# Fifteen projections of a mixer as three one-pass products of split operands

## The edit

Fifteen pieces (F1 to F4, lat0, lat1, F5 to F8, vo0 to vo3, g00) are split into a part rounded to fp32r and the rest: `w = high + low`, and so is `xnT`. Each product becomes three, high by high, high by low and low by high, in fp32r, summed in the same bank. ScalarE writes the high part into one of the three ring buffers that the first mixer left free, VectorE the rest into the piece's own buffer. VectorE does it between the taps of the convolution, from the eighth piece on after a fixed number of taps. `junk` moves to memory of its own.

```diff
@@ -258,14 +258,20 @@
         w0 += TT * CH * CV
         qkT = cols(work, w0, 2 * CH, S)
         qk_sq = cols(work, w0, TT, 2 * CH, CQK)
-        junk = work[:, w0:w0 + CQR]
+        x1_high, x1_low = (cols(work_r, w0 + KD * S * i, KD, S) for i in range(2))
         warg = [work[:, w0 + 768 * i:w0 + 768 * (i + 1)] for i in range(2)]
         h_t = cols(work, w0 + 1536, TT, AH, AD)
         w0 += 2 * CH * S
         rows = {r: work[0:64, w0 + S * i:w0 + S * (i + 1)] for i, r in enumerate((0, 1, 3, 4, 5))}
         rows[2] = rows[0]
         w0 += 5 * S
+        junk = work[:, w0:w0 + CQR]
+        w0 += CQR
         assert w0 <= WORK, w0
+
+        by_parts = [f"F{i}" for i in range(1, 5)] + [f"lat{i}" for i in range(2)]
+        by_parts += [f"F{i}" for i in range(5, 9)] + [f"vo{i}" for i in range(4)] + ["g00"]
+        part_high = [ring_r[MIX1_SLOTS + i].ap() for i in range(3)]
 
         def branch_gate(i, j):
             return ring[MIX1_SLOTS + i].ap()[:, 512 * j:512 * (j + 1)]
@@ -428,24 +434,38 @@
                     last = pe.transpose(ps[0:m, i * n:(i + 1) * n], src, ident[0:n, 0:n])
                 complete(last, name)
 
+            def parts_of(name):
+
+                whole = piece(name)
+                if name not in by_parts:
+                    return [(cols(whole, 0, KD, S), xnT)]
+                i = by_parts.index(name)
+                pe.wait_ge(sem("mix_rest"), i + 1)
+                high, low = cols(part_high[i % 3], 0, KD, S), cols(ring_r[slot_of(len(order) - 1)].ap(), 0, KD, S)
+                return [(high, x1_high), (high, x1_low), (low, x1_high)]
+
             def token_major(name, width):
 
-                w = cols(piece(name), 0, KD, S)
+                terms = parts_of(name)
                 ps = fill(name)
                 for t in range(TT):
                     for k in range(KD):
-                        last = pe.matmul(ps[:, t * S:t * S + width], xnT[:, k, t * P:(t + 1) * P],
-                                         w[:, k, 0:width], start=(k == 0), stop=(k == KD - 1))
+                        for i, (w, x) in enumerate(terms):
+                            last = pe.matmul(ps[:, t * S:t * S + width], x[:, k, t * P:(t + 1) * P],
+                                             w[:, k, 0:width], start=(k == 0 and i == 0),
+                                             stop=(k == KD - 1 and i == len(terms) - 1))
                 release(last, name)
 
             def feature_major(name, blocks=2):
 
-                w = cols(piece(name), 0, KD, S)
+                terms = parts_of(name)
                 ps = fill(name)
                 for b in range(blocks):
                     for k in range(KD):
-                        last = pe.matmul(ps[:, b * S:(b + 1) * S], w[:, k, b * P:(b + 1) * P],
-                                         xnT[:, k, :], start=(k == 0), stop=(k == KD - 1))
+                        for i, (w, x) in enumerate(terms):
+                            last = pe.matmul(ps[:, b * S:(b + 1) * S], w[:, k, b * P:(b + 1) * P], x[:, k, :],
+                                             start=(k == 0 and i == 0),
+                                             stop=(k == KD - 1 and i == len(terms) - 1))
                 release(last, name)
 
             def half_of(name, b):
@@ -566,6 +586,7 @@
                                      start=(k == 0), stop=(k == KD - 1))
             release(last, "gates_a")
             pe.wait_ge(sem("c_ready"), 2)
+            pe.wait_ge(sem("x1_low"), 1)
             for i in range(1, 5):
                 feature_major(f"F{i}")
                 if i % 2 == 0:
@@ -1206,18 +1227,34 @@
             square_sums(1)
             act.preload_act_table_set("sigmoid_and_others")
             act.activation(cact, V("c"), ACT.Sigmoid).then_inc(sem("c_sig"), 1)
+
+            def mix_high(i):
+
+                if i < len(by_parts):
+                    n = order.index(by_parts[i])
+                    act.wait_ge(landed[slot_of(n)], 16 * landings(n))
+                    if i >= 3:
+                        act.wait_ge(piece_used, order.index(by_parts[i - 3]) + 1)
+                    act.activation(part_high[i % 3], ring[slot_of(n)].ap(), ACT.Copy).then_inc(sem("mix_high"), 1)
+
+            act.wait_ge(sem("xnT_ready"), 4)
+            act.activation(x1_high, xnT, ACT.Copy).then_inc(sem("x1_high"), 1)
+            for i in range(3):
+                mix_high(i)
             for j in range(4):
                 act.wait_ge(*full(f"F{j + 1}"))
                 act.activation(sig_u[:, j, :], held(f"F{j + 1}")[:, S:2 * S],
                                ACT.Sigmoid).then_inc(sem("glu_gate"), 1)
+                mix_high(3 + j)
                 if j % 2:
                     read_parts(j // 2)
-            act.wait_ge(sem("xnT_ready"), 4)
             for i, n in enumerate((256, 256, 160)):
 
                 act.wait_ge(*full(f"lat{i}"))
                 act.activation(c_t[:, :, 256 * i:256 * i + n], cols(held(f"lat{i}"), 0, TT, S)[:, :, 0:n],
                                ACT.Copy).then_inc(emptied(f"lat{i}"), 1)
+                if i < 2:
+                    mix_high(7 + i)
                 if i == 0:
                     read_modulation(0)
                 if i == 1:
@@ -1233,6 +1270,7 @@
                 act.wait_ge(*full(f"F{h + 5}"))
                 act.activation(fqk[:, 2 * h:2 * h + 2, :], cols(held(f"F{h + 5}"), 0, 2, S),
                                ACT.Copy).then_inc(emptied(f"F{h + 5}"), 1)
+                mix_high(9 + h)
                 if h == 1:
                     read_modulation(1)
                 elif h < 3:
@@ -1243,6 +1281,7 @@
                     ins = act.activation(v_ext[:, t, 2 * i:2 * i + 2, 0:AD],
                                          cols(held(f"vo{i}"), t * S, 2, AD), ACT.Copy)
                 ins.then_inc(emptied(f"vo{i}"), 1)
+                mix_high(13 + i)
                 if i == 0:
                     read_parts(5)
                 else:
@@ -1722,7 +1761,17 @@
             tt(cact, cact, V("c"), ALU.mult).then_inc(sem("c_ready"), 1)
             by_32 = ident.rearrange("p (a b) -> p a b", b=32)[:, :, 0]
             dve.tensor_reduce(quarters, by_32, AX.X, ALU.add).then_inc(sem("c_ready"), 1)
-
+            dve.wait_ge(sem("x1_high"), 1)
+            tt(x1_low, xnT, x1_high, ALU.subtract).then_inc(sem("x1_low"), 1)
+
+            def mix_rest(i):
+
+                n = order.index(by_parts[i])
+                dve.wait_ge(sem("mix_high"), i + 1)
+                tt(ring_r[slot_of(n)].ap(), ring[slot_of(n)].ap(), part_high[i % 3],
+                   ALU.subtract).then_inc(sem("mix_rest"), 1)
+
+            mix_rest(0)
 
             dve.wait_ge(*full("gates_a"))
             ga = held("gates_a")
@@ -1732,14 +1781,19 @@
             stt(rows[4], rows[1], -1.0, rows[1], ALU.mult, ALU.max).then_inc(sem("forget_abs"), 1)
 
 
+            mix_rest(1)
+            mix_rest(2)
             for j in range(4):
                 dve.wait_ge(sem("glu_gate"), j + 1)
                 steps.link(tt(u_pad[:, j, BK // 2:BK // 2 + S], held(f"F{j + 1}")[:, 0:S],
                               sig_u[:, j, :], ALU.mult))
                 dve.nop().then_inc(emptied(f"F{j + 1}"), 1)
+                mix_rest(3 + j)
             taps = [0] * 4
-            for k in range(BK):
-                for j in range(4):
+
+            def convolve_taps(first, last):
+
+                for k, j in ((i // 4, i % 4) for i in range(first, last)):
                     tap = V("conv_w", 31 * j + k, 31 * j + k + 1)
                     if k == 0:
                         ins = ts(uc[:, j, :], u_pad[:, j, 0:S], tap, V("conv_b", j, j + 1), ALU.mult, ALU.add)
@@ -1747,9 +1801,15 @@
                         steps.settle(taps[j])
                         ins = stt(uc[:, j, :], u_pad[:, j, k:k + S], tap, uc[:, j, :], ALU.mult, ALU.add)
                     taps[j] = steps.mark(ins)
+
+            until = [14, 40] + [40 + 12 * i for i in range(1, 7)]
+            for i, (first, last) in enumerate(zip([0] + until, until)):
+                convolve_taps(first, last)
+                mix_rest(7 + i)
+            assert 7 + len(until) == len(by_parts)
+            convolve_taps(until[-1], 4 * BK)
             steps.settle()
             dve.nop().then_inc(sem("conv_done"), 1)
-
 
             for t in range(TT):
                 for name, a, n, gain in ((f"cqT{t}", 0, 3, V("cq_g")), (f"ckvT{t}", 3, 2, V("ckv_g"))):
```

## What the kernel has to compute

```python
xn = _rmsnorm(x, norm_g)
z = xn @ w_in
a_q, a_k, a_v, a_o, a_g, b_glu, c_q, c_kv, c_kr, gts = jnp.split(z, IN_OFFSETS, axis=-1)
...
u_a, u_g = jnp.split(b_glu, 2, axis=-1)
u = u_a * jax.nn.sigmoid(u_g)
u = lax.conv_general_dilated(u, conv_w[:, None, :], ...) + conv_b     # 31 taps, 512 channels
u = jax.nn.silu(_layernorm(u, conv_ln_g, conv_ln_b))
...
qh = (_rmsnorm(c_q, cq_norm_g) @ w_uq).reshape(B, S, C_HEADS, C_QK_DIM)
kv = (_rmsnorm(c_kv, ckv_norm_g) @ w_ukv).reshape(B, S, C_HEADS, C_NOPE + C_VDIM)
...
merged = g[..., 0, :] * y_a + g[..., 1, :] * y_b + g[..., 2, :] * y_c
return merged @ w_out
```

## Where the time went without the edit

| | before |
|---|---|
| time, median of 3 | 1965.38 us (1964.47 to 1973.73) |
| the profiled execution: its time, its span | 1967.18 us, 1965.4 us |
| TensorE products busy | 1801.3 us, 92% |
| VectorE, ScalarE busy | 475.4 us (24%), 293.7 us (15%) |
| TensorE products in the 150 us from 0 / of them after 25 us | 133.1 us / 125.0 of 125 |
| `feature_major` products (L447), the first 330 us | 448 records, 98.8 us |
| `token_major` products (L437), the first 330 us | 224 records, 47.5 us |
| convolution taps on VectorE (L1748) | 120 records, 47.6 us, 476 ns each |
| DMA queue of the stream, share of 16 engines | 76.1% |
| chain that ended last | PE 73%, DMA 17%, DVE 5%, ACT 3% |

### One profiled run, no edit

How to read it: one execution, slowest core, us unless ns; L and a number is a source line. 1 busy time by engine, 2 the same in 40 slices (tenths; PEclk the granted TensorE clock), 3 DMA queues, 4 the chain that set the end, 5 groups by cost and what they waited for, 6 DMA issues and landing times.

```text
span 1965.4 us, 24496 instructions
## 1 busy us (share of the span) xinstructions
PE 1801.3 (92%) x9002; PEld 905.0 (46%) x9002; DVE 475.4 (24%) x1096; ACT 293.7 (15%) x624; POOL 27.5 (1%) x37
## 2 busy tenths in 40 slices
PE   6999998878889999999988999987889999999996
PEld 5887877432222222222222278877444444444442
DVE  1814353120000000000000014834352222222222
ACT  1113411010000000000000022152211222112222
POOL 0000000000000000000000000011000000000000
PEclk9999999889999999999999999988899999999998
DMA  8665224549999999999999963200089999999995
GB/s 341 272 246 205 86 86 153 190 190 422 421 421 422 422 422 422 422 422 422 422 421 421 421 246 132 108 1 1 11 346 386 418 413 411 412 410 416 412 412 226
DMA packets 84179, 610.76 MB, mean 311 GB/s; under 512 B 9328, under 2 KB 9328, under 8 KB 10096
## 3 DMA queue, kind: packets, MB, share of 16 engines
q1 hardware_dynamic: 83936, 608.91, 76.1%
q10 hardware_dynamic: 144, 0.52, 0.1%
HBM read 702.72 MB, written 1.05 MB: 358 GB/s over the span
## 4 chain that ended last, share of the span: by engine, by line
PE 73%; DMA 17%; DVE 5%; ACT 3%; issue 1%; SPq 0%; DVEq 0%; ACTq 0%
PE bank L782 17%; DMA piece<-stream 16%; PE bank L1096 11%; PE bank L447 8%; PE bank L1107 6%; PE bank L437 4%; PE bank L1073 4%; PE bank L480 3%; PE bank L1122 3%; PE bank L697 2%; PE bank L759 2%; PE bank L456 2%; PE bank L428 1%; PE bank L807 1%; PE bank L541 1%
## 5 line engine op out<-in xcount | busy, mean ns | idle before, releaser
L759 PE MATMUL bank<-piece,work 128*32 128x512 f32 x1536 | 312.2, 598 | 48.6 <-DMA piece<-stream 45.7
L782 PE MATMUL bank<-piece,work 128*32 128x512 f32 x768 | 332.2, 592 | 10.8 <-DMA piece<-stream 10.1
L1096 PE MATMUL bank<-piece,work 128*32 128x512 f32 (+1 forms) x1536 | 226.6, 594 | 0.9 <-issue 0.9
L782 PEld LDWEIGHTS bank<-piece,work 128*32 128x32 f32 x768 | 83.1, 110 | 258.9 <-issue 258.0
L759 PEld LDWEIGHTS bank<-piece,work 128*32 128x32 f32 x1536 | 72.5, 109 | 261.1 <-issue 132.2
L447 PE MATMUL bank<-xnT,piece 128*128 128x256 f32 x768 | 169.0, 380 | 0.0
L447 PEld LDWEIGHTS bank<-xnT,piece 128*128 128x128 f32 x768 | 144.9, 190 | 21.2 <-issue 2.0
L1096 PEld LDWEIGHTS bank<-piece,work 128*32 128x32 f32 (+1 forms) x1536 | 67.4, 119 | 142.4 <-issue 141.1
L1107 PE MATMUL bank<-piece,work 128*32 128x512 f32 (+1 forms) x768 | 125.0, 609 | 6.4 <-DVE work_r L2419 3.4
L2010 DVE COPY work<-bank 128x384 f32<-128x384 f32 x16 | 8.9, 557 | 368.2 <-PE bank L770 368.2
L1423 ACT ACTIVATE work<-bank 96x512 f32<-96x512 f32 x16 | 9.5, 592 | 588.5 <-PE bank L759 588.5
(11 more groups left out here) (379 smaller groups left out, 1535.7 us busy)
## 6 DMA issues: line engine op xcount, KB each, us to landing
piece<-stream SPq DMA_DIRECT2D x379, 1024.0 KB
piece<-experts SPq DMA_DIRECT2D x288, 1024.0 KB
cst<-const_pack SPq DMA_DIRECT2D x1, 1105.0 KB, 7.1
x_t<-x SPq DMA_DIRECT2D x1, 1024.0 KB, 5.0
result<-xn_t SPq DMA_DIRECT2D x2, 512.0 KB, 2.7
vec<-vec_pack SPq DMA_DIRECT2D x1, 598.5 KB, 8.1
gmod<-final_w ACTq DMA_DIRECT2D x1, 512.0 KB, 3.5
```

What stands on the lines that cost most here:

```text
L759: last = pe.matmul(bank[2 * m + i % 2][CAP * t:CAP * (t + 1), :], xe[i % 2][:, k, :], w[:, c, :], start=(k == 0), stop=(k == KD - 1))
L782: last = pe.matmul(bank[4 + half][CAP * j:CAP * (j + 1), :], hid1T[j % 2][:, f % 4, f // 4, :], w[:, ff, half * 512:(half + 1) * 512], sta ...
L1096: last = pe.matmul(H_BANK[width * i:width * (i + 1), :], xg2[g // 2 % 2][:, k, c:c + width], w[i][:, kk, :], start=(k == 0), stop=(k == KD ...
```

## Measured

The kernel now needs 0.99% less time.

The kernel takes 1948.5 us (1946.9 to 1952.1, 4 runs) against 1966.6 us before (1964.5 to 1973.7, 4 runs): ratio 0.9901, 95% interval 0.9881 to 0.9921. That is 18 us less, outside the range that was given (1951.5 to 1961) and 1.9 times the 9.6 us that were forecast.

The account below looks back on a forecast made before the run. TensorE alone was taken to set the pace up to about 158 us. Fifteen projections give 9.7 to 10.5 us back, less perhaps half a microsecond: 1965.4 - 9.6, 1955.8 us; range 1951.5 to 1961.

Parts of the forecast that it names:

- the price of a one-pass product: Split projections: 131 to 133 ns each by the last stage's gather, 48 take 6.3 to 6.4 us, 0.65 to 0.7 less.
- TensorE was the bound up to 158 us: Up to about 158 us: TensorE alone sets the pace, its products following one another without a gap.
- the room that was counted: Splitting: about 1.9 us of ScalarE and 2.3 of VectorE a piece, against a piece every 7 to 8 us.
- The rival that long runs show the 188 ns of a load: Long runs: at 188 ns a load, a piece takes 9.0 us, 2.0 more, kernel 1995 us; slower given 0.10.
- No wait at the start: Start: parts of x and first piece ready at about 27.0 us, before the gate product ends at 27.6.
- nothing behind is paced by a clock of its own: After the projections: attention and expert stream follow, so the gain reaches the end, less perhaps half a microsecond.

Follow-up runs that it names:

- the second trace of the change: The changed kernel run once more without alteration, to get another trace: 1947.8 us, one run.

## Afterwards

### Why the prediction was too small

**The main cause of the measured outcome.** Each of the fifteen projections was 16 float32 products of 256 columns, 438 ns apiece, 7.0 us. As 48 one-pass products (one pass through the array each, in the rounded type) they take 5.7 to 5.95 us, 119 to 124 ns apiece. That is 1.18 us less a piece, on a stretch where TensorE alone sets the pace: 17.8 us in all, beside the 18.0 of the whole kernel. With all of the splitting kept and the products put back to float32 the pieces were at 7.0 us again and the kernel at 1970.7 us, 0.2% above before; with eleven pieces split the kernel gained 13.2 us. The Trainium skill, in "FP8 and Floating Point Precision", section "TensorE Precision Notes", counts four passes through the array for true FP32. The trace agrees. At half the clock a one-pass product of 512 columns took 427 ns, so 256 columns are one half of that; and a float32 product of 256 columns leaves two records, which at half the clock start 427 ns apart each, twice the one pass. So what three passes could save at the most is a quarter, and the change got a sixth (1.18 of 7.0).

**The step that failed: the price of a one-pass product.** The forecast took it from the gather of the last stage, eight products of the same shape, as 131 to 133 ns: the time from their start to the start of the next group, over eight. Inside such a group the products start about 119 ns apart; the rest is 0.1 us that the first product alone has, which a run of 48 pays once or not at all. At 131 to 133 ns a piece saves 0.65 to 0.7 us; at the interior 118 to 120 ns it would save about 1.3, and 1.18 was measured, edges of the runs included. An error of 12 ns looks small, but a product of before becomes three, and what is saved is the difference of two near numbers: 438 - 3 x 132 = 42 ns by the forecast's price, 438 - 3 x 120 = 78 ns by the interior one. So an error of a tenth in the price halved the gain that was forecast.

**What held.** TensorE was the bound up to 158 us and waits for no split piece; VectorE and ScalarE had the room that was counted, 2.3 and 1.9 us a piece. The start of the latent products moved 15.7 us and the start of the experts' products as well (400.65 against 416.40 us): nothing behind gave the gain back.

**The rival that long runs show the 188 ns of a load.** It did not happen: loads last 188 ns and overlap, one begins every 119 ns. A load does set a floor, though a lower one. With products of 128 columns in place of 256, the pace went from 119 to 112 ns only, and loads followed by a product of a single column start 112 ns apart as well. The Trainium skill, in "TensorE: Matmul & The Clock Gate", section "LDWEIGHTS (loading the stationary operand)", gives a load of P columns about P / 1.2 ns, whatever the number of rows; an estimate of 107 ns for 128 by it, near the 112 measured here. Whether the load or the columns hold the products of 256 columns at 119 ns was not separated.

**No wait at the start was expected, and none came, but F0 took 8.9 us, not 7.1.** F0 is the gate product ahead of the fifteen pieces, in float32 before and after. Its first eight records start 0.43 us apart instead of 0.21, half the pace. The profile's windows print a granted clock of 1.00 there, but the trace's clock record has no entry that early, and 1.00 is what a window shows without one. Its first entry, full clock, begins at 24.1 us after the change, and the pace doubles at 24.0; in the three other traces with a slow F0 it begins at 23.5, 24.0 and 25.1 us, and the pace doubles there too. In the trace before and in that with all products in float32, where F0 takes 7.1 us, it begins at 19.4 and 18.8 us, ahead of F0. The 16 transposes just before F0 took 3.65 us both before and after the change, against 1.97 us for 16 such at a clock of 1.00 later in the program. So TensorE started at half its clock in every trace, and F0 is slow as far as the full clock comes late. With the splitting moved behind F0, both other engines idle, F0 took 8.8 us all the same, so the splitting's reads are not the reason. Why the full clock came late in four traces and early in two, by chance or by something in the changed program, is open.

**The last 2 us.** Counted from before to after, the gain is 15.7 us at the latent products, 16.2 at the start of the second block, 18.3 at the first gather of its experts and 17.2 at the end of the trace; in the second trace of the change it is 15.2, 15.2, 17.3 and 19.4. The 2 us inside the second block come where TensorE's clock differs. The same 40 products took 6.33 us before, at a granted clock of 0.74, and 4.81 after, at 1.00. (A row has the window, its length, the busy times and counts of TensorE, its load side, VectorE, ScalarE and GpSimd, and then the granted clock.) Before:

```profile
1349.00:1355.60 6.60, 6.33 (x40) 6.17 (x40) 0.26 (x2) 1.79 (x3) 0.00 (x0) 0.74 0.00 0
```

After:

```profile
1333.20:1338.10 4.90, 4.81 (x40) 4.62 (x40) 0.18 (x1) 1.79 (x3) 0.00 (x0) 1.00 0.00 0
```

That is 1.5 of the 2 us; 16 transposes behind them took 3.67 and 2.95 us. The forecast said that nothing behind is paced by a clock of its own. It left out that TensorE's granted clock falls for short stretches; once the work starts 16 us earlier, they fall on other products. This won 2 us there, the late full clock at F0 lost 1.7. That the gain of the whole kernel (18.0 us, 15.5 to 23.4 by the interval) lies so near that of the pieces (17.8) is therefore in part luck.

### What to carry to other kernels

Three one-pass products of split operands beat one float32 product only by the difference of two near numbers, 3 x 119 against 438 ns here. So take the price of one from the spacing inside a run, never from a group's time divided by its count; where runs are short, add the 0.1 us of the first product. The change pays while TensorE alone is the bound, and while ScalarE has about 1.9 us and VectorE 2.3 us a megabyte to spare. Keep the columns many: three products of 128 columns took 336 ns, nearly the 357 of three with 256, for half the work.

### What the runs showed of the hardware

Weight loads of 128 columns follow one another about 112 ns apart at the full clock, whether 128 columns or a single one are then multiplied, and 214 ns (128 columns) at half the clock. One-pass products start 119 ns apart with 256 columns and 226 to 236 ns with 512. TensorE fed with products of 128 columns without pause was granted half its clock in three stretches (0.50 over 88.6 to 109 us, TensorE busy throughout), while the windows of the kernels before and after the change show 1.00 from 25 to 200 us. At the start of the program TensorE ran at half its pace in all six traces: 16 transposes from 15.7 us on took 3.65 us (3.48 in one), against 1.97 later. The full clock came at 19.4 and 18.8 us in two of them and at 23.5 to 25.1 in the other four, which cost the first products behind the transposes 1.5 to 2.3 us. A window of the profile that shows 1.00 ahead of the first entry of the clock record says nothing of the clock.
